# A two-block layer stack on one core: the lru gated input moves from GpSimd to VectorE, with smaller changes of order at the start, in z and in gate

**Profile.** The page is one execution under the profiler, slowest core; times in us unless marked ns, Lnnn a source line. Parts: engine busy times, 40 slices in busy tenths (PEclk is TensorE's granted clock), DMA queues, the critical chain, the costliest instruction groups (busy, mean ns, idle before and its releaser), DMA issues.

```text
span 3299.8 us, 65188 instructions
## 1 busy us (share of the span) xinstructions
PE 3278.2 (99%) x27636; PEld 3225.5 (98%) x27636; DVE 2315.4 (70%) x3020; ACT 1669.4 (51%) x2110; POOL 822.7 (25%) x814
## 2 busy tenths in 40 slices
PE   9999999999999999999999999999999999999999
PEld 9999999999999999999899999999998999999999
DVE  7986654678899944877878655555568887555554
ACT  5344444565588744655554444444455545444443
POOL 2622320055554400423323200010113332110000
PEclk9999999999999999999999999999999999999999
DMA  7565565556655565555454556555654554655655
GB/s 240 187 202 191 194 225 194 177 175 221 193 177 184 191 226 188 192 180 179 156 177 160 163 195 194 194 194 192 196 185 160 173 166 151 190 195 194 193 192 178
DMA packets 170626, 619.91 MB, mean 188 GB/s; under 512 B 19296, under 2 KB 21216, under 8 KB 169952
## 3 DMA queue, kind: packets, MB, share of 16 engines
q1 hardware_dynamic: 166176, 602.23, 56.0%
q10 hardware_dynamic: 4160, 13.51, 1.1%
HBM read 610.42 MB, written 4.19 MB: 186 GB/s over the span
## 4 chain that ended last, share of the span: by engine, by line
PE 90%; DVE 5%; ACT 3%; issue 1%; DMA 0%; POOL 0%; ACTq 0%; SPq 0%; DVEq 0%
PE banks L561 21%; PE banks L551 21%; PE banks L552 21%; PE banks L590 4%; PE pm L561 3%; PE pm L552 3%; PE pm L551 3%; PE banks L598 2%; DVE w_lo L1368 2%; PE banks L650 2%; PE banks L659 2%; PE banks L652 2%; PE pm L652 1%; PE pm L659 1%; PE pm L650 1%; ACT w_hi L950 1%
## 5 line engine op out<-in xcount | busy, mean ns | idle before, releaser
L1368 DVE TENSOR_TENSOR w_lo<-raw,w_hi 128x1024 fp32r<-128x1024 f32 x1144 | 1480.9, 1299 | 821.8 <-ACT w_hi L950 810.3
L950 ACT ACTIVATE w_hi<-raw 128x1024 fp32r<-128x1024 f32 x1143 | 1203.1, 1057 | 956.4 <-PE banks L561 657.1
L551 PE MATMUL banks<-xs,w_hi 128*128 128x256 f32 x4008 | 941.8, 277 | 0.3 <-ACT val L1261 0.3
L552 PE MATMUL banks<-xs,w_hi 128*128 128x256 f32 x4008 | 941.0, 277 | 0.0
L551 PEld LDWEIGHTS banks<-xs,w_hi 128*128 128x128 f32 x4008 | 753.5, 188 | 1.0 <-ACT val L1261 0.7
L552 PEld LDWEIGHTS banks<-xs,w_hi 128*128 128x128 f32 x4008 | 753.6, 188 | 0.3
L561 PE MATMUL banks<-xs,w_lo 128*128 128x256 f32 x4008 | 547.7, 278 | 0.0
L561 PEld LDWEIGHTS banks<-xs,w_lo 128*128 128x128 f32 x4008 | 497.0, 188 | 3.8 <-issue 3.3
L551 PE MATMUL pm<-xs,w_hi 128*128 128x256 f32 x952 | 223.7, 277 | 0.0
L552 PE MATMUL pm<-xs,w_hi 128*128 128x256 f32 x952 | 223.3, 277 | 0.0
L2049 POOL CAST merged<-act 128x256 fp32r<-128x256 f32 x32 | 41.1, 1286 | 715.3 <-DVE act L1818 715.3
(11 more groups left out here) (360 smaller groups left out, 5857.3 us busy)
## 6 DMA issues: line engine op xcount, KB each, us to landing
raw<-weights SPq DMA_DIRECT2D x1143, 512.0 KB, 3.4
wide<-x_in ACTq DMA_DIRECT2D x1, 2048.0 KB, 8.4
x_scratch<-wide ACTq DMA_DIRECT2D x1, 2048.0 KB, 9.9
wide<-x_scratch ACTq DMA_DIRECT2D x1, 2048.0 KB, 10.8
wide<-x_in ACTq DMA_DIRECT2D x3, 512.0 KB, 6.7
out_x<-wide SPq DMA_DIRECT2D x3, 512.0 KB, 6.4
w_st<-w_s ACTq DMA_DIRECT2D x2, 512.0 KB, 4.2
b_st<-b_s ACTq DMA_DIRECT2D x2, 512.0 KB, 5.4
```

Of the source, the lines that this page charges most:

```text
L551: nc.tensor.matmul(bank, w_hi[:, slot, w], x[:, 0:T], start=(k + t == 0), stop=False)
L552: nc.tensor.matmul(bank, w_hi[:, slot, w], x[:, T:2 * T], start=False, stop=False)
L950: nc.scalar.activation(w_hi[:, slot, :], raw[:, slot, :], ACT.Copy).then_inc(hi_done, 1)
L1368: nc.vector.tensor_tensor(w_lo[:, slot, :], raw[:, slot, :], w_hi[:, slot, :].bitcast(F32), ALU.subtract).then_inc(lo_done, 1)
```

**Starting point.**

- median of 3 runs: 3300.12 us (3299.42 to 3301.04)
- the profiled execution's own time: 3301.65 us
- its span: 3299.8 us
- TensorE matmul busy: 3278.2 us (99%), 27636 matmuls
- VectorE busy: 2315.4 us (70%)
- ScalarE busy: 1669.4 us (51%)
- GpSimd busy: 822.7 us (25%)
- granted TensorE clock: 1.00 of full speed in all slices
- 900 to 1160 us (lru and its edges): TensorE 252.82 us busy of 260.00, VectorE 231.29, ScalarE 202.25, GpSimd 125.94
- VectorE's one_minus_a2 (128 x 512, scalar_tensor_tensor): 675 ns in the median, 16 of them
- first product of the first stage: starts at 7.03 us after 1.2 us idle, released by ScalarE's w_hi
- HBM traffic: 186 GB/s over the span

**Computes.**

```python
def rglru(x, wa, ba, wx, bx, lam):          # x: (B,S,E), 16 heads of 256 channels
    xb = x.reshape(B, S, LRU_HEADS, LRU_BLOCK)
    r = sigmoid(einsum('bshi,hij->bshj', xb, wa) + ba)
    ig = sigmoid(einsum('bshi,hij->bshj', xb, wx) + bx)
    log_a = -LRU_C * r * softplus(-lam)
    a = exp(log_a)
    mult = sqrt(maximum(-expm1(2.0 * log_a), 0.0))
    bterm = mult * ig * x                    # ig * x is the gated input
    h = associative_scan(a1*a2, a2*b1 + b2)  # h[t] = a[t] h[t-1] + bterm[t]
    return h
...
# one layer of the first block
h = rmsnorm(x, g_pre[i]); u, z = split(h @ w_in[i])
y = rglru(causal_depthwise_conv(u)) if i % 2 else pool_mixer(u)
y = y * silu(z)
x = x + rmsnorm(y @ w_out[i], g_post[i])
gate = sigmoid(rmsnorm(x, g_ple_in[i]) @ w_ple_gate[i])
x = x + rmsnorm((p[i] @ w_ple[i]) * gate, g_ple_out[i])
```

**Patch.** In lru, the gated input is made by VectorE in one operation (in the fourth unit of a head), and GpSimd waits for it by a semaphore; GpSimd's splitting of z follows the product with the root instead of preceding it. VectorE makes one_minus_a2 before it reads z. The first of a head's two z tanh moves from the fourth unit of the head to the second unit of the next, beside the other. In the first stage ScalarE's queue issues the gain columns after the first part of x, and the rest of the channel table later; the third part of x is issued after the first unit's high parts; the first unit's products are done in two halves, and keep_warm has 12 rounds instead of 14. The gate stages of layers 0 and 1 get a settle pair in their seventh unit.

```diff
--- before.py
+++ after.py
@@ -289,6 +289,7 @@
             sem("att_qsq"), sem("att_rsq"), sem("att_qms"), sem("att_root"), sem("att_diag"),
             sem("att_spread"), sem("att_krstd"), sem("att_read"),
             sem("att_rep"), sem("att_roped"))
+        lru_gated = sem("lru_gated")
         att_columns, att_rrows, att_scaled = sem("att_columns"), sem("att_rrows"), sem("att_scaled")
         gla_folded = sem("gla_folded")
         q_turned, q_cleared, q_moved, att_scores, att_max, att_exp, att_probs, att_turned, att_pt, att_o, att_done = (
@@ -500,10 +501,8 @@
 
             sp.dma_start(raw[:, 0, 0:UNIT // 2], weights[0][:, 0:UNIT // 2]).then_inc(raw_half, 16)
             sp.dma_start(raw[:, 0, UNIT // 2:], weights[0][:, UNIT // 2:]).then_inc(raw_in[0], 16)
-            sp.dma_start(chan[:, 0:ND], channels[:, 0:ND]).then_inc(gain_in, 16)
             for n in range(1, LOOKAHEAD):
                 load(n, n % SLOTS)
-            sp.dma_start(chan[:, ND:], channels[:, ND:]).then_inc(chan_in, 16)
 
             def store(i, j0, j1):
 
@@ -612,16 +611,18 @@
                 w_of = [slice(c * P, (c + 1) * P) for c in range(UNIT_TILES)]
                 bank_of = [product_bank(s, j // 4, j % 4) for k, j in tile_of]
                 pe.wait_ge(x_hi, 1)
-                pe.wait_ge(half_hi, 1)
-                for c, (k, j) in enumerate(tile_of):
-                    if c == UNIT_TILES // 2:
-                        pe.wait_ge(hi_done, 1)
-                    nc.tensor.matmul(bank_of[c], w_hi[:, 0, w_of[c]], operand[:, k, 0:T], start=(j < 4), stop=False,
-                                     skip_group_check=True)
-                ready(0)
-                for c, (k, j) in enumerate(tile_of):
-                    nc.tensor.matmul(bank_of[c], w_hi[:, 0, w_of[c]], operand[:, k, T:2 * T], start=False, stop=False,
-                                     skip_group_check=True)
+                for first_, made in ((0, half_hi), (UNIT_TILES // 2, hi_done)):
+                    tiles = range(first_, first_ + UNIT_TILES // 2)
+                    pe.wait_ge(made, 1)
+                    for c in tiles:
+                        k, j = tile_of[c]
+                        nc.tensor.matmul(bank_of[c], w_hi[:, 0, w_of[c]], operand[:, k, 0:T], start=(j < 4),
+                                         stop=False, skip_group_check=True)
+                    ready(0)
+                    for c in tiles:
+                        k, j = tile_of[c]
+                        nc.tensor.matmul(bank_of[c], w_hi[:, 0, w_of[c]], operand[:, k, T:2 * T], start=False,
+                                         stop=False, skip_group_check=True)
                 pe.wait_ge(lo_done, 1)
                 for c, (k, j) in enumerate(tile_of):
                     ins = nc.tensor.matmul(bank_of[c], w_lo[:, 0, w_of[c]], operand[:, k, 0:T], start=False,
@@ -651,8 +652,8 @@
                                          stop=False, skip_group_check=True)
                         nc.tensor.matmul(bank, w_hi[:, slot, w], operand[:, k, T:2 * T], start=False, stop=False,
                                          skip_group_check=True)
-                    if s.name in ("conv", "gqk") and 0 < s.layer < 3 and u == 6:
-                        settle((s.layer - 1, "gate"), slot, UNIT_TILES - 1, operand[:, tile_of[-1][0], 0:P])
+                    if s.name in ("conv", "gqk", "gate") and s.layer + (s.name == "gate") in (1, 2) and u == 6:
+                        settle((s.layer, "out") if s.name == "gate" else (s.layer - 1, "gate"), slot, UNIT_TILES - 1, operand[:, tile_of[-1][0], 0:P])
                     pe.wait_ge(lo_done, s.unit0 + u + 1)
                     for c, (k, j) in enumerate(tile_of):
                         bank, w = product_bank(s, j // 4, j % 4), slice(c * P, (c + 1) * P)
@@ -879,7 +880,7 @@
 
             side = None
             pe.wait_ge(mean_made, 1)
-            keep_warm(14)
+            keep_warm(12)
             pe.wait_ge(consts_ready, 1)
             feeds = 0
             for n, s in enumerate(stages):
@@ -989,6 +990,7 @@
                         w = slice(first_ * UNIT // 2, (first_ + 1) * UNIT // 2)
                         sc.wait_ge(ready_, 16)
                         nc.scalar.activation(w_hi[:, 0, w], raw[:, 0, w], ACT.Copy).then_inc(made, 1)
+                    fetch_x(2)
                     hi_tiles(f, gain, 1)
                     fetch_x(3)
                     split_hi(1, 1, 0)
@@ -1003,6 +1005,7 @@
                     split(2)
                     sc.dma_start(inv_count[:], inv_counts).then_inc(counts_in, 16)
                     split(3)
+                    sc.dma_start(chan[:, ND:], channels[:, ND:]).then_inc(chan_in, 16)
                     squares(f, 1)
                     split(4)
                     hi_tiles(f, gain, 4)
@@ -1162,8 +1165,8 @@
                                 .then_inc(att_exp, 1)
 
             fetch_x(0)
+            sc.dma_start(chan[:, 0:ND], channels[:, 0:ND]).then_inc(gain_in, 16)
             fetch_x(1)
-            fetch_x(2)
             sc.wait_ge(mean_made, 1)
             nc.scalar.activation(power[:, 5:6], mean_d[:, 0:1], ACT.Copy)
             sc.wait_ge(gain_in, 16)
@@ -1235,11 +1238,11 @@
                                 head(i, h)
                             elif q == 1:
                                 if i or h:
-                                    tanh_z(*((i, h - 1) if h else (i - 1, 3)), 1)
+                                    for j in range(2):
+                                        tanh_z(*((i, h - 1) if h else (i - 1, 3)), j)
                             elif q == 2:
                                 head_decay(i, h)
                             elif q == 3:
-                                tanh_z(i, h, 0)
                                 head_root(i, h)
                         for i_, j in events(s, i, u):
                             m = i_ * s.width + j
@@ -1286,7 +1289,8 @@
                                 nc.scalar.activation(act[:, j % 4, :], val[:, j % 4, :], ACT.Tanh,
                                                      scale=0.5).then_inc(act_ready, 1)
                         if s.name == "squared" and l and i == 0 and u == 0:
-                            tanh_z(HEADS // 4 - 1, 3, 1)
+                            for j in range(2):
+                                tanh_z(HEADS // 4 - 1, 3, j)
                         if s.name == "squared" and i == 0 and u == 6:
                             sc.wait_ge(res_ready, s.base["q"])
                             sc.dma_start(x_buf, x_scratch if l else x_in).then_inc(x_loaded, 16)
@@ -1917,6 +1921,14 @@
                                                    op0=ALU.add, op1=ALU.mult)\
                         .then_inc(lru_m, 1)
 
+                def gated_input(i, h):
+
+                    t, m = i * 4 + h, i * 8 + 2 * h
+                    gate_ = lru_act[h % 2][:, 2:4, :]
+                    ve.wait_ge(*read_of(s, i, 6 * h + 3))
+                    nc.vector.scalar_tensor_tensor(out=gate_, in0=gate_, scalar=1.0, in1=wide[:, m:m + 2, :],
+                                                   op0=ALU.add, op1=ALU.mult).then_inc(lru_gated, 1)
+
                 def scan(i, h):
 
                     t, m = i * 4 + h, i * 8 + 2 * h
@@ -1955,8 +1967,10 @@
                             finish_z(*last, 0)
                             finish_z(*last, 1)
                     elif q == 2:
+                        one_minus_a2(i, h)
                         read_z(i, h, 0)
-                        one_minus_a2(i, h)
+                    elif q == 3:
+                        gated_input(i, h)
                     elif q == 4:
                         read_z(i, h, 1)
 
@@ -2165,18 +2179,11 @@
                         for h in range(4):
                             t, m = i * 4 + h, i * 8 + 2 * h
 
-                            u_ = wide[:, m:m + 2, :]
                             gate_ = lru_act[h % 2][:, 2:4, :]
-                            gp.wait_ge(*read_of(s, i, 6 * h + 3))
-                            link(nc.gpsimd.tensor_tensor(gate_, gate_, ones_col[:, None, :].broadcast_to([P, 2, T]),
-                                                         ALU.add))
-                            link(nc.gpsimd.tensor_tensor(gate_, gate_, u_, ALU.mult))
-                            if t:
-                                split_z(t - 1)
+                            gp.wait_ge(lru_gated, t + 1)
                             b_ = lru_act[h % 2][:, 0:2, :]
                             gp.wait_ge(lru_root, t + 1)
                             nc.gpsimd.tensor_tensor(b_, b_, gate_, ALU.mult).then_inc(lru_b, 1)
-                        if t == HEADS - 1:
                             split_z(t)
                     elif s.name in ("vb", "ub"):
                         for j in range(s.width):
```

**Outcome.** Change in run time: -0.42%.

The changed kernel takes 3287.27 us in the median of 5 runs (3286.16 to 3288.62), the kernel before 3301.04 us (3299.42 to 3304.56, 5 runs): ratio 0.9958, 95% interval 0.9947 to 0.9969, 13.8 us less. The profiled span fell from 3299.8 to 3284.4 us; the granted clock is 1.00 in both.

A forecast was written before the change was run, and what follows sets the result against it. TensorE, busy 99% of the span, was taken to bound the kernel. Savings of 12 us in lru, 1.8 in gate and 0.4 at the start sum to 14.2 us, so 3286 us, range 3280 to 3294.

The forecast's parts named there:

- The net work of VectorE: In lru, VectorE gains one operation of about 0.68 us a head; shorter decay products give back more, 2 x 0.6 us.
- The size in lru: In lru, nearly all of TensorE's stops were expected to go: 12 us of the 13.8 lost there.
- the loss of 0.92 us a head: In lru, 14.52 us a head against 13.6 for five undisturbed TensorE units; 13.8 us in all over 15 heads.
- The square root no longer waits behind z: In lru, the square root would no longer wait behind the reading of z; no separate size given.
- Gate: Settle pair restores 2.72 us units from 2.83; nine units in two layers save 2.0 us, pairs cost 0.2, net 1.8.
- Start: At the kernel's start, the gain arrives earlier, saving about 0.4 us of the 1.2 that TensorE waits, an estimate.
- The way to the other side: In lru, VectorE gains 11 us of work; if its slow operations stay slow, stops grow, to about 3309 us; slower 0.03.

**Why the prediction was right in its sum and direction, and wrong in two of its accounts.**

**Main cause.** In lru of the kernel before, a head took 14.70 us, set by a loop through VectorE and ScalarE, while TensorE's five units need 13.6. The loop was that long because GpSimd's two gated-input operations, 1086 and 1298 ns, ran at the same time as VectorE's decay products and held them up: 952 ns in the median instead of about 350. Without them a head takes 13.6 us. That the load itself is the cause was shown by adding two such GpSimd operations on a tile that nobody reads to the changed kernel: heads went from 13.6 to 14.44 us and the kernel from 3287.3 to 3296.1 us (one run). The load fell on VectorE's scans there and not on its decay products. With only the order of z and root put back as before, the kernel stayed at 3286.85 us. With the lru part of the change alone it took 3288.41 us against 3300.64 before, 12.2 us less of the 13.8; the stretch of the trace that holds lru is 530.47 us in it, 530.46 with the whole change and 543.10 before. That stretch is the surer measure of lru, since the same trace has both gates quicker by 1.70 us, which the lru part did not touch. The start and the gates together are left with the 1.1 us between 3288.41 and 3287.27, which lies within the spread of the runs (3286.2 to 3289.35 and 3286.16 to 3288.62).

**The net work of VectorE: right.** The prediction held that 0.68 us more a head for the gated input is less than what the decay products give back, two times 0.6 us. They gave back 1.6 us a head, 25.6 us in all (32 products, 1162 to 363 ns in the mean), and the new operation costs 10.9 (680 ns, 16 times). w_lo got quicker as foretold, 1482 to 1373 ns in the mean. The operation that makes 1 - a2 went from 675 to 880 ns, which wasn't foretold; it comes with the new order, since with the old order of z it took 676. VectorE still stood idle for 29.3 us before its w_lo, so this cost nothing.

**The size in lru: right, 12 us forecast, 12.6 measured** between the same two square roots of the traces. **But the account behind it was wrong.** It split the loss of 0.92 us a head into stops (7.2 us in all) and, for all the rest (6.6 us), a slower pace after each stop, two losses side by side. There is only one, the length of the VectorE and ScalarE loop. With a pair of small matmuls in every head that keeps the pace at 2.72 us a unit, the kernel before stayed at 3302.0 us and its heads at 14.70 us; only the stops changed, 0.81 to 0.57 us, by the 0.24 that the pair took. A head with slow units (2.83 us) had a stop of 0.29 us and one with quick units 0.81: both end when w_lo comes. Slow units stood in four heads only and can have cost about 2.1 us there (four times 0.53, an estimate from the stops of 0.81 and 0.28 us); most of the rest is 0.29 us that each of the 12 stops cost beyond what its row shows. The sum came out because it was made as the whole length of a head less TensorE's own work, and not from the parts. Even so its closeness is in part luck. The 0.92 us is an average over ScalarE's tanh; the loop was 1.10 us too long from the second head on, while TensorE, fed from the ring of slots, kept 13.6 us for four heads and lost 12.7 us in the other twelve. And 12 of the 13.8 us stood for nearly all stops, a share that no row gave; in the changed kernel none was left in lru.

**"The square root no longer waits behind z": true, but not needed.** With GpSimd's two operations put back and the new order kept, heads took 14.17 us and the kernel 3292.11. So the order alone takes 0.5 us off a head (7.8 us over lru). The lighter GpSimd alone takes the loop below 13.6 us (13.47 us in two early heads), where TensorE sets the head and the order earns nothing more.

**Gate, 1.8 us forecast by the settle pair: about the right amount, from the wrong cause.** Between the square roots around them the two gates gained 1.46 and 1.43 us, and their units do run at 2.72 us instead of 2.83. But in the changed kernel the quick pace is there from the gate's second unit, at 633.44 us, while the pair comes in the seventh, at 648.85; there it only costs (a unit of 2.96 us). And with no pair at all, in the kernel with only the lru part, both gates ran at 2.72 and took 48.94 us each, 0.24 and 0.27 less than with it. In the run with the old order of z, where the gate of layer 0 happened to enter at 2.83, the pair did bring it to 2.72 (unit starts 644.78, 647.61, then 650.63, 653.35). There, and in two other traces where the gate of layer 1 entered at 2.83 us, the gate took 49.87 to 49.89 us instead of 50.64. So the pair is an insurance against a pace that differed from trace to trace: it is worth about 0.76 us when it is needed and costs about 0.24 when not, where the prediction had 0.9 us for each and 0.1 as its cost. Why the pace differed stays open.

**Start, 0.4 us: right at the first product, nothing at the end.** The gain columns landed earlier and the first product began at 6.44 us instead of 7.03. By the first square root the changed kernel was 0.49 us behind, since its first units took longer (2.91 and 3.01 us) and five from 31.56 to 45 us ran at 2.83 us; at the next it was level. In the traces of four kernels with the new start the first square root came at 47.80 to 48.66 us, in three with the old one at 47.84 to 48.74: no difference that these traces show.

**The way to the other side,** slower VectorE operations that stay slow beside the new one, didn't come, but it was the right fear: with GpSimd's load added on top of the new operation, VectorE had no idle time before w_lo at all, and 8.8 of the 13.8 us were lost. No kernel had this load together with the old order of z, so how near to the forecast's 3309 us it could come wasn't measured.

The Trainium skill's page "SBUF — State Buffer", section "Who interferes with whom", says that GpSimd and VectorE share a pair of ports that one of them takes for a whole instruction while the other is blocked, for VectorE operations with two SBUF inputs and for some tensor_scalar ones. The traces agree: at 952.01 us in the kernel before, two decay products took 2.33 us together and ended 0.15 us after GpSimd's two operations (951.72 to 954.19), and the scans, which read two tiles, took 1419 ns with GpSimd's load beneath them and 669 without.

**What to carry to other kernels.**

When a helper engine's operation slows the engine on the path, weigh what it holds up against what it does: here 2.4 us of GpSimd's work a head cost VectorE 1.6 us in its decay products alone, and doing it on VectorE cost 0.68. Price a stage by the longest loop through its engines against the bottleneck's own work, not by adding up stops and slower pace, which pay for each other. Where two changes each shorten such a loop, only as much counts as brings it under the bottleneck; undo each by itself to see which one was needed. And before crediting a gain to an edit nearby, look in the trace whether it begins at that edit.

**What the runs showed of the hardware.**

- TensorE's pace had two levels in this stream of 256-column matmuls, 113.3 and 118 ns from start to start (2.72 and 2.83 us for 24), at the same granted clock of 1.00. It changed, one way or the other, after a mean-square product (the gates), after a stop (lru of the kernel before), and once for no cause that the trace shows (31.56 us), and a pair of 128-column matmuls brought the quick one back each time that it was needed. The Trainium skill's "TensorE: Matmul & The Clock Gate", section "Back-to-back issue gap", gives columns / 2.4 + 2.5 ns for a single one, which is 109 ns for 256, an estimate; the quick level here is 4 ns above it. What holds the slower level stays open.
- Load from GpSimd fell on the VectorE operation that ran at that moment: two operations of the same size lengthened the decay products in one kernel (952 ns in the median) and the scans in another (669 to 1419 ns), as their start moved by about a microsecond against the scans. It goes the other way too: GpSimd's product with the root took 1300 ns in the kernel before and 2217 where it ran beside VectorE's w_lo. Not every operation is hit: VectorE's reading of z from a bank of products stayed at 0.41 us beneath that same product (1052.11 us in the changed kernel).
- The ring of slots hides a slower stage for a while: with heads 1.1 us too long the first stop came in the fifth head, with 0.84 us in the seventh, with 0.57 us in the ninth. VectorE's lag had by then grown to 2.9 us (13.21 + 3 x 14.69 less 4 x 13.6), 4.8 us (13.61 + 15.04 + 4 x 14.44 less 6 x 13.6) and 3.5 us (12.26 + 15.03 + 6 x 14.17 less 8 x 13.6).
